# Convolution moved into its product's stream, last norm by halves, and several orders changed

## The edit

The order of the six column groups of the convolution's input product becomes 2, 4, 0, 3, 5, 1, each is evicted to its own tile (the second factor of the gate product is multiplied in on eviction), and turning, taps, gating and splitting are put between the products. The last layer norm works by row block and half row with `bn_stats`, its first row block is finished by ScalarE and GpSimd, and three stores replace one. In the first layer the tables are made after the splits and evictions they preceded. The adaLN loads of the output products start two units ahead of their sum instead of five, the last of the three groups of the second layer moves to the cross-attention output, and the column vectors are turned at unit 9. ScalarE waits for the row factor behind the first four weight units, and the sum in the query product follows the product.

```diff
-ADA_OUTS = (7, 12, 17)
+ADA_OUTS, ADA_OUTS_2, COLUMNS_AT = (7, 12, 17), (7, 13), 9
+CONV_GROUPS = (2, 4, 0, 3, 5, 1)
...
 # SyncE
             def ffn_out(...):
-                extra = ada_extra([at - 5 for at in ada])
+                extra = ada_extra([at - 2 for at in ada])
...
-            def store_x():
+            def last_ln(res, units):
...
-                sp.wait_ge(sems["x_new"], my.next("x_new", T * made[0]))
-                sp.dma_start(out[0].rearrange("(t p) d -> p t d", p=P), x[:, :, :]).then_inc(*my.up("out_stored", 16))
-                sp.wait_ge(sems["out_stored"], my.at("out_stored", 16))
+                to = out[0].rearrange("(t p) d -> p t d", p=P)
+                sp.wait_ge(sems["first_done"], my.next("first_done"))
+                sp.dma_start(to[:, 0, :], x[:, 0, :]).then_inc(*my.up("out_stored", 16))
+                for half in range(2):
+                    at = slice(half * GW, (half + 1) * GW)
+                    sp.wait_ge(sems["x_new"], my.at("x_new", T * made[0] + half + 1))
+                    sp.dma_start(to[:, 1, at], x[:, 1, at]).then_inc(*my.up("out_stored", 16))
+                sp.wait_ge(sems["out_stored"], my.at("out_stored", 48))
 # ScalarE
             def products_in(l):
                 split(2 * RING)
                 if l == 0:
-                    tables()
+                    act.wait_ge(sems["start_in"], my.next("start_in", 16 * START_LOADS))
...
+                if l == 0:
+                    tables()
                 split(RING)
...
             def ffn_in(w, rms=False, ada=False, aside=False):
-                if rms:
-                    act.wait_ge(sems["rstd"], my.at("rstd", n["rstd"]))
...
                 split(4)
+                if rms:
+                    act.wait_ge(sems["rstd"], my.at("rstd", n["rstd"]))
                 silu(0, lambda g, t, lo, hi: first_out(aside, t, lo, hi))
 # VectorE
             def products_in(l):
                 dve.wait_ge(*my.last())
+                scaled_out("zin", 0, IN_GW, 0, R_X, "taken")
                 if l == 0:
                     angles()
-                scaled_out("zin", 0, IN_GW, 0, R_X, "taken")
...
                 if l == 0:
                     tables()
-                    distances()
                 dve.wait_ge(sems["w_used"], my.at("w_used", n["w_used"] + 4))
                 rope_keys()
                 scaled_out("zin", 2, IN_GW, 0, R_X, "taken")
+                if l == 0:
+                    distances()
...
+            def last_ln(res, units):
+                dve.wait_ge(sems["rows_in"], my.next("rows_in", 48))
+                def half_of(t, half):
+                    b, at = bank(2 * t + half), slice(half * GW, (half + 1) * GW)
+                    step(dve.scalar_tensor_tensor(b, b, res, rows[:, 0, at], ALU.mult, ALU.mult))
+                    step(dve.scalar_tensor_tensor(b, x[:, t, at], ALPHA, b, ALU.mult, ALU.add))
+                    step(dve.bn_stats(moments[:, half, :], b))
+                def spread_of(t, name):
+                    step(dve.bn_aggr(mean_var[:, t, :], moments[:, :, :]))
+                    root(stat[:, 8 + t:9 + t], (mean_var[:, t, 1:2],), "dve", times=D)
+                    dve.wait_ge(*my.last())
+                for half in range(2):
+                    dve.wait_ge(sems["y_ready"], my.next("y_ready"))
+                    half_of(0, half)
+                spread_of(0, "rstd")
+                dve.tensor_scalar(stat[:, 12:13], mean_var[:, 0, 0:1], stat[:, 8:9], -1.0, ALU.mult, ALU.mult).then_inc(*my.up("rstd"))
+                dve.wait_ge(sems["y_ready"], my.next("y_ready"))
+                half_of(1, 0)
+                dve.wait_ge(sems["w_used"], my.next("w_used", units))
+                half_of(1, 1)
+                spread_of(1, "dve")
+                for half in range(2):
+                    b, at = bank(2 + half), slice(half * GW, (half + 1) * GW)
+                    step(dve.scalar_tensor_tensor(b, b, mean_var[:, 1, 0:1], rows[:, 1, at], ALU.subtract, ALU.mult))
+                    dve.scalar_tensor_tensor(x[:, 1, at], b, stat[:, 9:10], rows[:, 2, at], ALU.mult, ALU.add).then_inc(*my.up("x_new"))
...
+            def convolve(kp):
+                dve.wait_ge(sems["conv_u"], my.next("conv_u"))
+                for c in range(2):
+                    k = 2 * kp + c
+                    u, y = ps[:, TURN + kp % 2, c * SEQ:(c + 1) * SEQ], conv_y[:, k, :]
+                    w = [cols[:, G_CONV + j * KC + k:G_CONV + j * KC + k + 1] for j in range(3)]
+                    step(dve.tensor_scalar(y, u, w[1], None, ALU.mult))
+                    step(dve.scalar_tensor_tensor(y[:, 1:SEQ], u[:, 0:SEQ - 1], w[0], y[:, 1:SEQ], ALU.mult, ALU.add))
+                    ins_ = dve.scalar_tensor_tensor(y[:, 0:SEQ - 1], u[:, 1:SEQ], w[2], y[:, 0:SEQ - 1], ALU.mult, ALU.add)
+                ins_.then_inc(*my.up("shaped"))
...
+            def products_conv(w):
+                evict(0)
+                evict(1)
+                evict(2)
+                convolve(0)
+                convolve(1)
+                evict(3)
+                gated(0)
+                gated(1)
+                low_conv(0)
+                low_conv(1)
+                evict(4)
+                convolve(2)
+                convolve(3)
+                evict(5)
 # TensorE
             def products_q(w):
                 group_by_tile((0, 2), GW, fresh=True)
-                group((1, 3), GW, after={2: ada_sum})
+                group((1, 3), GW)
+                ada_sum()
...
+            def products_conv(w):
+                y0 = n["shaped"]
+                first_group(GW, False)
+                group((1, 3), GW)
+                n["taken"] += 2
+                def halves_of_u():
+                    pe.wait_ge(sems["taken"], my.at("taken", n["taken"] - 1))
+                    turn_free(out=True)
+                    turn_conv(conv_u, 0, TURN)
+                    turn_conv(conv_u, 1, TURN)
+                def halves_of_b():
+                    pe.wait_ge(sems["taken"], my.at("taken", n["taken"] - 1))
+                    turn_conv(conv_b, 0, OUT)
+                    turn_conv(conv_b, 1, OUT)
+                def rest_of_u():
+                    pe.wait_ge(sems["taken"], my.at("taken", n["taken"]))
+                    for kp in (2, 3):
+                        pe.wait_ge(sems["shaped"], my.at("shaped", y0 + kp - 1))
+                        turn_conv(conv_u, kp, TURN)
+                for i in range(2, len(CONV_GROUPS)):
+                    pe.wait_ge(sems["taken"], my.at("taken", n["taken"] - 1))
+                    after = {3: {0: halves_of_u}, 4: {0: halves_of_b}, 5: {1: rest_of_u}}.get(i)
+                    group((i % 2, i % 2 + 2), GW, after=after)
+                    n["taken"] += 1
...
             def ffn_out(...):
                     if k in ada:
                         ada_sum()
+                    if k == COLUMNS_AT and columns is not None:
+                        ada_columns(columns)
                 pe.wait_ge(sems["split_lo"], my.at("split_lo", n["split_lo"]))
-                if columns is not None:
-                    ada_columns(columns)
```

More of the change, by code:

```diff
@@ L355, in build @@
             "start_act",
+            "first_done",
             "out_stored",
@@ L525, in product_columns @@
             else:
-                tile = {"zin": zin, "q_x": tok_x, "qkv": qkv, "bch": bch}[dst]
+                tile = {"zin": zin, "q_x": tok_x, "qkv": qkv}[dst]
             return tile[:, :, g * width:(g + 1) * width]
@@ L651, in products, with products_y @@
                 stream("na_w_qkv" if w == "na_w_kv" else w, first, 4 * groups)
+            def products_conv(w):
+                for g in CONV_GROUPS:
+                    stream(w, 4 * g, 4, rolled=False)
             def kv_weights(w):
+                if n_kv[0] == 0:
+                    for j in range(7):
+                        src = bass.AP(ins["na_rpb_2"].tensor, (4 + j) * RPB_W + 15,
+                                      [(RPB_H * RPB_W, NA_H), (-1, GRID), (1, GRID)])
+                        sp.dma_start(rpb_w[:, :, j, :], src).then_inc(sems["rpb_out"], 16)
                 stream(w, 0, KV_UNITS)
                 n_kv[0] = my.n["units"]
-            def products_y(w, keys=False, ada_load=False, sums=False, done=0):
+            def products_y(w, keys=False, ada_load=False, sums=0, done=0, conv=False):
                 if not ada_load:
@@ L660, in products_y @@
                     return
-                extra = ada_extra([3 if keys else 0])
+                extra = ada_extra([3] if keys else [0, 3][0:sums])
                 if keys:
@@ L687, in ffn_in, with ffn_out @@
                 stored[0] += times - 1
-            def ffn_out(w, ada=(), columns=None, then=None):
-                extra = ada_extra([at - 5 for at in ada])
+            def ffn_out(w, ada=(), columns=None, then=None, last=False):
+                extra = ada_extra([at - 2 for at in ada])
                 if columns is not None:
```

(136 more changed lines are left out.)

93 lines of the change are left out of this document (50 added, 43 removed).

## The program it belongs to

```python
def short_conv_mixer(h, w_in, conv_w, w_out):
    b_gate, c_gate, hv = jnp.split(h @ w_in, 3, axis=-1)
    u = c_gate * hv
    n = u.shape[1]
    pad = CONV_W // 2                       # CONV_W = 3
    up = jnp.pad(u, ((0, 0), (pad, pad), (0, 0)))
    y = conv_w[0] * up[:, 0:n]
    for j in range(1, CONV_W):
        y = y + conv_w[j] * up[:, j:j + n]
    return (b_gate * y) @ w_out

def post_norm_update(x, y, gate, res_w, g, b):
    return layer_norm(DN_ALPHA * x + res_w * gate * y, g, b)

# second_block, for each layer i
    m = (s_c @ ada_w[i] + ada_b[i]).reshape(B, N_MOD, 1, D)
    ...
    x = post_norm_update(x, y_lat, m[:, 5], 1.0, ln_g[i, 1], ln_b[i, 1])
    x = half_step_ffn(x, m[:, 6], m[:, 7], m[:, 8], ffn_w_in[i, 1], ffn_w_out[i, 1], ln_g[i, 2], ln_b[i, 2])
```

## Where the time went without the edit

| | |
|---|---|
| median of 3 runs | 2320.15 us (2317.98 to 2320.23) |
| profiled execution, its own time | 2314.6 us |
| its span | 2312.8 us |
| TensorE matmul busy | 2160.7 us (93%) |
| GpSimd busy | 1700.0 us (74%) |
| ScalarE busy | 1077.4 us (47%) |
| VectorE busy | 985.8 us (43%) |
| mean granted TensorE clock | 0.983 |

### Profiler output for the unedited kernel

One profiled execution on the slowest core, in us unless ns is written; L12 is line 12 of the kernel. 1 busy time (PEld: TensorE's weight loads), 2 busy tenths in 40 slices (PEclk: granted clock), 3 DMA queues, 4 the chain that ended last, 5 costly groups with the idle time before them and its releaser, 6 DMA issues.

```text
span 2312.8 us, 32414 instructions
## 1 busy us (share of the span) xinstructions
PE 2160.7 (93%) x10191; PEld 1747.6 (76%) x10191; DVE 985.8 (43%) x1888; ACT 1077.4 (47%) x1659; POOL 1700.0 (74%) x1367
## 2 busy tenths in 40 slices
PE   5998899999998998899999999999999999979996
PEld 4787778778877787788778777787887787766885
DVE  5555576753555454444544434454113210444112
ACT  4464344345654443444454354555444443434442
POOL 5645388777454886698888879727986988767985
PEclk9999999999999999899999999999999999999998
DMA  6434277765343778587787865524665656444663
GB/s 209 136 120 158 91 282 263 242 201 162 116 149 121 279 255 288 197 300 258 264 282 263 295 204 154 159 78 141 192 203 155 183 186 212 138 153 147 191 207 100
DMA packets 135703, 447.10 MB, mean 193 GB/s; under 512 B 22507, under 2 KB 28099, under 8 KB 135609
## 3 DMA queue, kind: packets, MB, share of 16 engines
q1 hardware_dynamic: 128920, 426.62, 56.0%
q10 hardware_dynamic: 6688, 19.23, 2.5%
HBM read 444.60 MB, written 3.03 MB: 194 GB/s over the span
## 4 chain that ended last, share of the span: by engine, by line
POOL 48%; issue 29%; PE 19%; DVE 1%; POOLq 1%; ACT 0%; DMA 0%; SPq 0%; ACTq 0%; DVEq 0%
POOL w_lo L766 48%; PE ps L1977 5%; PE ps L1978 5%; PE ps L1979 5%; PE ps L2438 1%; PE ps L2403 1%; PE ps L2426 1%; PE ps L2255 1%; POOLq L183 0%; PE ps L2399 0%; POOLq L764 0%; PE ps L2369 0%; PE ps L2174 0%; PE ps L2371 0%; DVE mstat L1738 0%
## 5 line engine op out<-in xcount | busy, mean ns | idle before, releaser
L766 POOL TENSOR_TENSOR w_lo<-land,w_hi 128x512 fp32r<-128x512 f32 x1308 | 1664.0, 1307 | 554.1 <-ACT w_hi L858 552.9
L858 ACT ACTIVATE w_hi<-land 128x1024 fp32r<-128x1024 f32 x654 | 691.6, 1060 | 955.7 <-PE ps L1979 706.0
L1977 PE MATMUL ps<-w_hi,h_hi 128*128 128x512 f32 (+1 forms) x1872 | 745.6, 398 | 64.9 <-DVE h_lo L1425 30.8
L1979 PE MATMUL ps<-w_hi,h_lo 128*128 128x512 f32 (+1 forms) x1872 | 732.4, 391 | 0.0
L1978 PE MATMUL ps<-w_lo,h_hi 128*128 128x512 f32 (+1 forms) x1872 | 731.8, 391 | 0.0
L1977 PEld LDWEIGHTS ps<-w_hi,h_hi 128*128 128x128 f32 x1872 | 353.7, 189 | 162.7 <-issue 45.7
L1979 PEld LDWEIGHTS ps<-w_hi,h_lo 128*128 128x128 f32 x1872 | 353.5, 189 | 75.4
L1978 PEld LDWEIGHTS ps<-w_lo,h_hi 128*128 128x128 f32 x1872 | 353.8, 189 | 68.9
L1448 DVE TENSOR_TENSOR hid_lo<-ps,hid_hi 128x512 f32 (+1 forms) x77 | 53.2, 691 | 570.3 <-ACT hid_hi L999 570.3
L1977 PE MATMUL ps<-w_hi,hid_hi 128*128 128x512 f32 x616 | 246.9, 401 | 12.9 <-POOL w_lo L766 12.9
L1978 PE MATMUL ps<-w_lo,hid_hi 128*128 128x512 f32 x616 | 244.7, 397 | 0.0
(11 more groups left out here) (265 smaller groups left out, 1916.7 us busy)
## 6 DMA issues: line engine op xcount, KB each, us to landing
land<-ffn_w_in_dram SPq DMA_DIRECT2D x220, 512.0 KB, 3.6
ada_land<-ada_w_dram SPq DMA_DIRECT2D x144, 512.0 KB, 5.2
land<-ffn_w_out_dram SPq DMA_DIRECT2D x110, 512.0 KB, 3.9
land<-w_ffn_in_dram SPq DMA_DIRECT2D x88, 512.0 KB, 3.9
land<-w_ffn_out_dram SPq DMA_DIRECT2D x44, 512.0 KB, 4.2
land<-na_w_qkv_dram SPq DMA_DIRECT2D x40, 512.0 KB, 4.1
land<-w_xkv_dram SPq DMA_DIRECT2D x32, 512.0 KB, 3.5
land<-w_in_dram SPq DMA_DIRECT2D x32, 488.0 KB, 3.5
```

Source lines behind the costliest of these rows:

```text
L766: done = pool.tensor_tensor(w_lo[:, slot, half], land[:, slot, half], w_hi[:, slot, half].bitcast(F32), ALU.subtract)
L858: act.activation(w_hi[:, slot, :], land[:, slot, :], ACT.Copy).then_inc(*my.up("hi_ready"))
L1977: pe.matmul(dst, lh, wh, start=first, stop=False)
L1979: done = pe.matmul(dst, ll, wh, start=False, stop=last)
```

## Forecast, written ahead of the run

TensorE was taken as never far from the bound, GpSimd close behind, with stops of the matmul stream to be won. Terms 14 - 1 + 5 + 4 + 3 = 25 us gave 2295 us, range 2282 to 2308.

## Measured

Faster: a run takes 1.6% less time than it did.

The changed kernel takes 2281.7 us in the median (2280.91 to 2284.06, 4 runs) against 2319.73 us of the kernel before (2317.98 to 2320.23, 4 runs): a ratio of 0.9843, 95% interval 0.9827 to 0.9859. The profiled execution's span fell from 2312.8 to 2279.6 us, by 33.2 us.

What follows compares the result with a forecast made beforehand.

Steps and rivals of the forecast that it cites:

- the convolution: Seam between the convolution's two products: transposes, taps and splits move into the stream, 14 us less, against 1 us for GpSimd.
- 3 us for the clock and the last split: In the convolution: about 3 us less for granted clock and last split, on top of 10.7 us of TensorE waits.
- a slower GpSimd: In the convolution: VectorE's work within the stream may slow GpSimd a little, priced at 1 us lost.
- The tail: At the end, last normalisation and store: half-row passes and a last store a quarter as large, about 5 us less.
- The first layer: TensorE waited 5.8 us for `zin`; the eviction now comes before the distance tables, 4 us less.
- The high halves ahead of the row factor: High halves made ahead of the row factor should take 3 us from TensorE's waits for GpSimd.
- The adaLN order: Loads three units later, nearer their sum: queue freed for weights, but TensorE already waited 4.9 us for `ada_lo`; booked zero.
- its rival: Eleven output-product sums each wait about 3 us for later loads; with slower GpSimd, ends at 2327 us; slower given 0.03.

Runs made afterwards that it cites:

- the kernel whose waits were filled for too long: The kernel before with idle matmuls (12, 6 and 3) put into the three waits of the convolution: 2323.43 us against 2317.08 us, ratio 1.0030.

## Review

### Why the prediction was right or wrong

The kernel got faster as forecast, by 36 us instead of 25 us, and ended just under the forecast range. The main cause was the convolution, as forecast. But several terms of the sum were off or missing, in both directions, and it is luck that they cancelled so far. Units are weight units in the order of the stream, and the lead is how much earlier the changed kernel starts the same product.

- **The main cause: the convolution (forecast 13 us net).** The prediction took off the two waits of TensorE in the convolution, 10.7 us, and 3 us for the clock and the last split, and put 1 us against it for a slower GpSimd. Mechanism right, size too small: with this part alone the kernel took 2298.84 us against 2320.13 us, 21 us less (18 to 25 us), and its trace gains 17.5 us at this place. In the changed kernel's trace the gap between the two products shrinks from 18.06 to 0.22 us. The mis-sized term is the 3 us, which measured 6.5 to 7 us: the 32 transposes took 7.3 us in the stop, at 0.22 us each, and take 3.2 us in the stream, at 0.10 us each, and some 2.4 us were won in the output product, a wait of 1.4 us for the last split among them. The clock alone is not the cause: with TensorE kept busy through the waits of the old convolution the granted clock stayed at 1.00 (0.74 before) and transposes took 0.11 us, but the kernel took 2316.42 us against 2317.8 us, since VectorE's chain of taps and splits still ended last. GpSimd paid next to nothing: its operation took 1.36 us on average in the input product of the changed kernel and 1.35 us before.
- **The tail (forecast 5 us).** Right: behind the start of the last product 11.7 us remain instead of 17.6 us, so 5.9 us.
- **The first layer (forecast 4 us of the 5.8 us wait for `zin`).** This step failed as it stood. That wait went, and the changed kernel was 7 us ahead at the ninth unit, but 0.4 us at the eighteenth. The next eviction that TensorE needs stands behind a chain of VectorE's small operations, which takes 11.0 us (10.5 us before), since seven of its 19 operations take 1.2 us, beside a busy GpSimd, and not 0.16 us as the others; it ended only 3.1 us earlier. TensorE waited 2.2 us for it and 4.4 us for low parts, and behind these waits its granted clock was 0.50, where the kernel before had 1.00; this took another 2.7 us. With this order alone the kernel took 2313.78 us against 2317.08 us, a ratio of 0.9986 with an interval from 0.9971 to 1.0000.
- **The high halves ahead of the row factor (forecast 3 us).** Right in kind, too small: the lead grows by 2.4 us at the feed-forward input of the first layer, where TensorE's wait for low parts fell from 2.4 to 0.2 us, and by 2.5 us at that of the second. No run had this part alone.
- **The query sum (not priced).** The prediction never came to it. In the changed kernel's trace the lead grows by 6.7 us where the sum of the query product was moved behind it, in the first layer, and by as much in the trace of the kernel with this move alone. By its times, 2312.55 us against 2317.08 us with a ratio of 0.9984 (0.9967 to 1.0001), the gain isn't clear of zero.
- **The adaLN order (forecast zero).** This is the step that failed most. With that order alone put back, the changed kernel took 2271.34 us instead of 2281.7 us; in the traces the difference is 10.6 us. The prediction saw that the loads start nearer to their sums and, as its rival, that each of eleven sums might wait 3 us for them. TensorE's other waits for these sums come to 4.3 us in all. What cost was one wait of 11.6 us, because the folds of the column vectors, 14.7 us of VectorE's time beside a busy GpSimd, stood ahead of the last group in VectorE's order, and 5.4 us of late weights where two groups were loaded in one short product.
- **The bias-table copies (not priced).** The change also moved seven copies of 256 KB from the second layer's output product to the first layer. In the kernel before TensorE waited 6.2 us for one late weight beside them, and 6.7 to 7.8 us in all five traces of kernels that left them there; in the two traces with the copies moved the longest such wait is 0.7 us. With the adaLN order put back, so that this stage differs from the kernel before mainly in these copies, the lead grows there by up to 9.2 us, and 7.7 us remain behind the stage. No run moved the copies alone, so this share is argued from traces.

In the traces the sum is 33.2 us: some 18 at the convolution, 6 at the end, 7 by the query sum, 5 by the high halves, 7 by the copies, little in the first layer, and 10 to 11 lost again by the adaLN order. Seen from TensorE, 22.7 us of it are time in which it was not busy, and 10.5 us are the same instructions taking less, at a mean granted clock of 0.990 instead of 0.983; the prediction priced the clock in the convolution alone. The changed kernel's trace and that with the adaLN order put back show each of these gains within 0.5 us of each other. A share that rests on one execution alone is less sure: in the trace of the kernel whose waits were filled for too long, a stretch of 16 units that no edit touches took 9.7 us longer than in the kernel before.

### What to carry to other kernels

Price a serial stage between two streams by its whole gap, from the last product to the next, and not by the named waits: the short work in between is slower there too. A part of a change that is booked at zero needs the same look as the others: follow the engine's order through it, and ask what stands ahead of the operation that the stream waits for. And if a stream hangs on small elementwise work, as here, place it where GpSimd stands still, or on PSUM operands.

### What the runs showed of the hardware

A VectorE operation on a few elements per partition whose inputs lie in SBUF took 0.16 us with GpSimd still and mostly about 1.2 us with GpSimd running without a pause, close to the 1.30 us that one GpSimd operation takes; with an input in PSUM the same small product took 0.17 us at all 24 places of the changed kernel (0.168 to 0.170 us), at 17 of them with GpSimd busy throughout. The Trainium skill, "SBUF — State Buffer", section "SBUF: two separate sides", says that VectorE and GpSimd share one pair of SBUF ports as an exclusive lock, held for a whole instruction and taken by VectorE for two SBUF inputs or in a two-port mode. By that rule such an operation waits until the running GpSimd instruction ends, and the traces agree: 1.19 to 1.33 us for the nine folds and 1.19 to 1.22 us for the first small steps, and 0.16 us for the same steps with GpSimd at rest. In the kernel before, one step that began at 60.08 us, just ahead of a GpSimd operation, took 0.16 us too, while the steps on either side of it took 1.2 us. The taps of the new convolution read PSUM and took 0.48 us each inside the stream, with GpSimd busy.

An idle matmul of the identity times the 512 columns of the distance table took 0.86 to 0.94 us in the filled waits (5.31 us for 6); filling with more than the wait holds turned a small gain into a loss of 3.6 us at that place.
